# Trunk groups of one block and three, and PSUM operands for the expert rows of the last two blocks

**Profiler page.** One profiled execution on the slowest core, in us unless ns is written; L12 is line 12 of the kernel. 1 busy time (PEld: TensorE's weight loads), 2 busy tenths in 40 slices (PEclk: granted clock), 3 DMA queues, 4 the chain that ended last, 5 costly groups with the idle time before them and its releaser, 6 DMA issues. The chain is left out here.

```text
span 2066.4 us, 17787 instructions
## 1 busy us (share of the span) xinstructions
PE 1251.2 (61%) x4342; PEld 810.3 (39%) x4342; DVE 1419.2 (69%) x3044; ACT 372.6 (18%) x916; POOL 1222.3 (59%) x1092
## 2 busy tenths in 40 slices
PE   7899889465566477886767866644433333443333
PEld 6588777342343233664545544422211111111111
DVE  1214322799889977877766677889888985665666
ACT  4421122011123232221112111111110110000101
POOL 0000000576556777766767776777777777777775
PEclk9899999777778688997988978777766666777677
DMA  6233222799878899998999998999999999999997
GB/s 222 82 123 123 102 92 103 293 364 323 281 261 309 319 357 348 355 347 331 401 331 381 355 400 323 352 321 340 329 322 340 339 323 338 387 370 334 336 376 308
DMA packets 165981, 621.92 MB, mean 301 GB/s; under 512 B 23184, under 2 KB 23440, under 8 KB 156944
## 3 DMA queue, kind: packets, MB, share of 16 engines
q0 software_dynamic: 147456, 536.94, 70.7%
q1 hardware_dynamic: 18448, 84.06, 10.9%
HBM read 618.83 MB, written 2.10 MB: 300 GB/s over the span
## 5 line engine op out<-in xcount | busy, mean ns | idle before, releaser
L484 PE MATMUL bank<-rows,diag 128*128 128x512 f32 x1024 | 548.2, 684 | 617.6 <-ACT diag L911 435.7
L1551 POOL DMA_INDIRECT rows<-in_u_experts,stage_u x512 | 605.7, 1183 | 227.4 <-issue 133.8
L1551 POOL DMA_INDIRECT rows<-in_v_experts,stage_v x512 | 589.9, 1152 | 217.5 <-issue 137.8
L1218 DVE CUSTOM_DVE_ANT_0 rows<-rows,t_cur 128x1024 f32<-128x1024 f32 x512 | 607.0, 1225 | 88.4 <-DMA rows<-in_u_experts,stage_u 82.3
L484 PEld LDWEIGHTS bank<-rows,diag 128*128 128x128 f32 x1024 | 211.3, 218 | 919.2 <-issue 383.8
L1235 DVE SCALAR_TENSOR_TENSOR h_sb<-rows,pick_w,h_sb 128x1024 f32<-128x1024 f32 x256 | 329.3, 1286 | 142.0 <-DMA rows<-in_v_experts,stage_v 135.2
L1544 POOL COPY stage_u<-expert 128x16 uint32 (+1 forms) x32 | 13.8, 432 | 383.5 <-DVE expert L1324 383.4
L562 PE MATMUL bank<-a_t,w_ring 128*128 128x256 f32 x768 | 175.6, 389 | 8.9 <-DVE a_t L1184 4.8
L562 PEld LDWEIGHTS bank<-a_t,w_ring 128*128 128x128 f32 x768 | 149.9, 196 | 34.6 <-issue 14.2
L548 PE MATMUL bank<-w_ring,a_t 128*128 128x256 f32 (+1 forms) x704 | 151.5, 377 | 2.8 <-DVE a_t L1184 2.5
L548 PEld LDWEIGHTS bank<-w_ring,a_t 128*128 128x128 f32 x704 | 132.1, 193 | 23.3 <-issue 6.7
(11 more groups left out here) (146 smaller groups left out, 1205.3 us busy)
## 6 DMA issues: line engine op xcount, KB each, us to landing
w_ring<-in_w SPq DMA_DIRECT2D x70, 1024.0 KB, 7.0
rows<-in_u_experts,stage_u POOLq DMA_INDIRECT x512, 6.2
rows<-in_v_experts,stage_v POOLq DMA_INDIRECT x512, 6.2
w_ring<-in_w SPq DMA_DIRECT2D x4, 576.0 KB, 5.5
h_sb<-in_x SPq DMA_DIRECT2D x4, 512.0 KB, 5.9
out<-h_sb SPq DMA_DIRECT2D x4, 512.0 KB, 6.5
w_ring<-in_w SPq DMA_DIRECT2D x2, 640.0 KB, 8.6
rows<-in_mem SPq DMA_DIRECT2D x2, 512.0 KB, 14.4
```

What stands on the lines that cost most here:

```text
L484: ins = pe.matmul(banks[SUM_BANK + i][:, :], diag[:, nth_pick, :], rows[:, s, i * 512:(i + 1) * 512], start=start, stop=stop)
L1218: nc.vector.tensor_tensor_reduce(out=rows[:, s, :], in0=rows[:, s, :], in1=t_cur[:, :], scale=1.0, scalar=0.0, op0=ALU.mult, op1=ALU.add, ...
L1551: nc.gpsimd.indirect_dma_start(rows[:, s, :], None, table[0], bass.IndirectOffsetOnAxis(ap=stage[:, k:k + 1], axis=0)).then_inc(row_in[s], 16)
```

**Starting point.**

| what | value |
|---|---|
| time, median of 3 | 2090.2 us |
| profiled execution: its own time, its span | 2068.68 us, 2066.4 us |
| TensorE matmul busy | 1251.2 us (61%) |
| VectorE busy | 1419.2 us (69%) |
| ScalarE busy | 372.6 us (18%) |
| GpSimd busy | 1222.3 us (59%) |
| moved by DMA | 621.92 MB, mean 301 GB/s |
| granted TensorE clock, mean | 0.806 of full speed |

**Task.**

```python
def reference(x, mem, ...):
    a = rmsnorm(h, g_mix)
    h = h + hybrid_mixer(a, ...)
    a = rmsnorm(h, g_xattn)
    h = h + memory_cross_attention(a, rmsnorm(mem, g_mem), ...)
    a = rmsnorm(h, g_ffn)
    h = h + peer_ffn(a, w_pq, sub_keys, u_experts, v_experts)
    return rmsnorm(h, g_final)

def peer_ffn(a, w_pq, sub_keys, u_experts, v_experts):
    q = (t @ w_pq).reshape(T, 8, 2, 128)
    s = jnp.einsum('thpd,pkd->thpk', q, sub_keys)
    top_s, top_i = lax.top_k(s, 16)
    cand = top_s[:, :, 0, :, None] + top_s[:, :, 1, None, :]
    best_s, best_c = lax.top_k(cand.reshape(T, 8, 256), 16)
    expert = i1 * 128 + i2          # of the chosen pairs
    gate = jax.nn.softmax(best_s, axis=-1)
    act = gelu(einsum('thkd,td->thk', u_experts[expert], t))
    return einsum('thk,thkd->td', gate * act, v_experts[expert])
```

**Modification.** The groups become (0) and (1, 2, 3). With three blocks in a group its buffers grow, so the ring of weights gets three slots, and the scratch space is halved by laying several temporaries over other buffers. The first group's two first memory products stand in its one block. The places of the plan follow the sizes of the groups; the last group now has 16 late choices of pairs. As `loop_from` is eight heads into the last group, it is 16 instead of 24: all of block 1 runs in the last group's choice, and blocks 2 and 3 after it in loops. For these two blocks the dots read the tokens from PSUM (banks 0 and 1) and VectorE's sums are kept in PSUM (banks 2 and 3), cleared ahead and added to `h_sb` at the end of the block.

```diff
-GROUPS = ((0, 1), (2, 3))
+GROUPS = ((0,), (1, 2, 3))
...
-W_SLOTS = 4
+W_SLOTS = 3
+MEM_FIRST = 1 if len(GROUPS[0]) == 1 else 2
...
-SCRATCH = 3840
+SCRATCH = 1920
...
-        out += memory[:1] + [(g, "uq", 0), (g, "uq", 1), (g, "ukv", 0)] + memory[1:]
+        out += memory[:MEM_FIRST] + [(g, "uq", 0), (g, "uq", 1), (g, "ukv", 0)] + memory[MEM_FIRST:]
...
-             + ["gap"] + ["x"] * (XH * nb) + ["gap"] + ["add"] * 4 + ["gap"] * 2 + ["choose"] * (4 * PH))
-    return kinds + ["late"] * PH if g == len(GROUPS) - 1 else kinds
+             + ["gap"] + ["x"] * (XH * nb) + ["gap"] + ["add"] * 4 + ["gap"] * 2 + ["choose"] * ((nb + 2) * PH))
+    return kinds + ["late"] * (PH * (nb - 1)) if g == len(GROUPS) - 1 else kinds
...
-    places = [[(g, i, SHARES[kind]) for i, kind in enumerate(places_of(g))] for g in range(len(GROUPS))]
+    def share(g, kind):
+        return SHARES[kind] * (len(GROUPS[g]) / 2 if kind in ("mp", "add") else 1)
+
+    places = [[(g, i, share(g, kind)) for i, kind in enumerate(places_of(g))] for g in range(len(GROUPS))]
...
-    out = {(g + 1, i): (h, GROUPS[g][1]) for g in range(last) for h, i in enumerate(LATE)}
+    out = {(g + 1, i): (h, GROUPS[g][1]) for g in range(last) if len(GROUPS[g]) == 2 for h, i in enumerate(LATE)}
     first = places_of(last).index("late")
-    out.update({(last, first + h): (h, GROUPS[last][1]) for h in range(PH)})
+    out.update({(last, first + j * PH + h): (h, b) for j, b in enumerate(GROUPS[last][1:]) for h in range(PH)})
     return out
+
+
+def key_slot(h, b):
+    blocks = next(g for g in GROUPS if b in g)
+    j = b - blocks[0]
+    return 1 + h + PH * (j - 1) if j else 0
...
-        banks = [ctx.enter_context(nc.psum_tensor(f"bank{k}", [P, 512], F32)) for k in range(8)]
+        psum = ctx.enter_context(nc.psum_tensor("psum", [P, 8, 512], F32))
+        banks = [psum[:, k, :] for k in range(8)]
+        t_psum = psum[:, 0:2, :].rearrange("p a b -> p (a b)")
+        h_psum = psum[:, 2:4, :].rearrange("p a b -> p (a b)")
...
-        mp = cut(GMAX, QR + KVR + ROPE)
-        lora_t = cut(5, P)
+        mp = mix[:, :, D - (QR + KVR + ROPE):]
+        lora_t = probs[:, 1:3, :].rearrange("p a b -> p (a b)")[:, 0:5 * P].rearrange("p (c n) -> p c n", c=5)
...
-        ret_qk = cut(3, 2 * RD)
-        ret_qk_t = cut(2, 2 * RD)
-        ret_s = cut(2, RD)
-        ret_kz = cut(2, RD)
         ret_gate = cut(3, RD)
-        ret_e = cut(RD)
+        flat = probs[:, :, :].rearrange("p a b -> p (a b)")
+        ret_qk = flat[:, 0:6 * RD].rearrange("p (a b) -> p a b", a=3)
+        ret_s = flat[:, 6 * RD:8 * RD].rearrange("p (a b) -> p a b", a=2)
+        ret_kz = flat[:, 8 * RD:10 * RD].rearrange("p (a b) -> p a b", a=2)
+        ret_e = flat[:, 10 * RD:11 * RD]
+        ret_qk_t = probs_t[:, :, 256:512]
...
             def expert_step(head, b, step):
 
+                tokens = t_psum if b * PH >= loop_from else t_cur[:, :]
+                sums = h_psum if b * PH >= loop_from else h_sb[:, b, :]
...
-                    nc.vector.tensor_tensor_reduce(out=rows[:, s, :], in0=rows[:, s, :], in1=t_cur[:, :], scale=1.0,
+                    nc.vector.tensor_tensor_reduce(out=rows[:, s, :], in0=rows[:, s, :], in1=tokens, scale=1.0,
...
-                    nc.vector.scalar_tensor_tensor(h_sb[:, b, :], rows[:, s, :], pick_w[:, k:k + 1], h_sb[:, b, :],
+                    nc.vector.scalar_tensor_tensor(sums, rows[:, s, :], pick_w[:, k:k + 1], sums,
                                                    ALU.mult, ALU.add).then_inc(dve_used, 1)
...
             def take_sum(b):
 
                 dve.wait_ge(pe_used, PE_ROWS + (b + 1) * PH * PE_ROWS)
+                if b * PH >= loop_from:
+                    link(nc.vector.tensor_tensor(h_sb[:, b, :], h_sb[:, b, :], h_psum, ALU.add))
...
+                tokens = t_psum if b * PH >= loop_from else t_cur[:, :]
+                if b * PH >= loop_from:
+                    link(nc.vector.memset(h_psum, 0.0))
+                link(nc.vector.scalar_tensor_tensor(tokens, h_sb[:, b, :], rstd[:, n:n + 1], g_rows[:, :],
                                                     ALU.mult, ALU.mult), t_ready)
...
-                    choose_keys(h, blocks[1], 1 + h)
-                    hook(g)
-            for _ in range(PH):
+                    for b in blocks[1:]:
+                        choose_keys(h, b, key_slot(h, b))
+                        hook(g)
+            for _ in range(PH * (len(GROUPS[-1]) - 1)):
                 hook(len(GROUPS) - 1)
```

More of the change, by code:

```diff
@@ L185 @@
 assert UNROLL * 2 * TOPK % ROWS == 0
-assert all(len(g) == 2 for g in GROUPS)
+assert all(len(g) <= 2 for g in GROUPS[:-1])
 class Head:
@@ L351, in cut @@
                                 **dict(zip(names, shape)))
-        mp = cut(GMAX, QR + KVR + ROPE)
-        lora_t = cut(5, P)
+        mp = mix[:, :, D - (QR + KVR + ROPE):]
+        lora_t = probs[:, 1:3, :].rearrange("p a b -> p (a b)")[:, 0:5 * P].rearrange("p (c n) -> p c n", c=5)
         k_cat = cut(H, QK)
         q_cat = cut(H, QK)
-        q_t = scratch[:, GMAX * (QR + KVR + ROPE):][:, 0:H * P].rearrange("p (h n) -> p h n", h=H)
+        q_t = scratch[:, 0:H * P].rearrange("p (h n) -> p h n", h=H)
         rot_a, rot_b = probs_t[:, 0, 0:256], probs_t[:, 1, 0:256]
@@ L365, in build_trunk @@
         ret_in = cut(3, 4 * RD)
-        ret_qk = cut(3, 2 * RD)
-        ret_qk_t = cut(2, 2 * RD)
-        ret_s = cut(2, RD)
-        ret_kz = cut(2, RD)
         ret_gate = cut(3, RD)
-        ret_e = cut(RD)
+        flat = probs[:, :, :].rearrange("p a b -> p (a b)")
[4 more added lines that the diff above has]
+        ret_qk_t = probs_t[:, :, 256:512]
         at[0] = 0
         xq_t = cut(2, 2, GMAX * P)
[L375 to L379, removed]
+        rest = probs_t[:, 0, 0:2 * KEYS].rearrange("p (a b) -> p a b", a=2)
+        square = flat[:, 0:D]
+        key_s = sb("key_s", [P, 1 + PH * (GMAX - 1), 2, TOPK])
+        key_i = sb("key_i", [P, 1 + PH * (GMAX - 1), 2, TOPK], U32)
         hit = sb("hit", [P, 2, TOPK, TOPK])
@@ L611, in _ @@
                 for j, b in enumerate(blocks):
-                    if g == 0:
-                        memory_product(j)
+                    if g == 0 and j == 0:
+                        for n in range(MEM_FIRST):
+                            memory_product(n)
                     pe.wait_ge(lora_normed.sem, b + 1)
@@ L659, in _ @@
                             turn_over(tl, lambda c: probs[:, i % (LAG + 1), c * P:(c + 1) * P], b + 1)
-                        if g == 0 and b == blocks[-1] and h < 2 * XH - 2:
-                            memory_product(h + 2)
+                        if g == 0 and b == blocks[-1] and h < 2 * XH - MEM_FIRST:
+                            memory_product(h + MEM_FIRST)
                         if h > LAG:
@@ L988, in _ @@
                          lora_std)
-                    if g == 0:
-                        empty_memory(j)
+                    if g == 0 and j == 0:
+                        for n in range(MEM_FIRST):
+                            empty_memory(n)
                     for i, n in ((0, 3), (1, 2)):
@@ L1030, in _ @@
                             empty(tl, probs_t[:, i % 2, 0:(b + 1) * P], tl.ap[:, 0:(b + 1) * P])
-                        if g == 0 and b == blocks[-1] and h < 2 * XH - 2:
-                            empty_memory(h + 2)
+                        if g == 0 and b == blocks[-1] and h < 2 * XH - MEM_FIRST:
+                            empty_memory(h + MEM_FIRST)
                         if h < H:
@@ L1126, in _ @@
                         gates(h - 1, blocks[0])
-                        for _ in range(3):
+                        for _ in range(nb + 1):
                             hook(g)
-            for _ in range(PH):
+            for _ in range(PH * (len(GROUPS[-1]) - 1)):
                 hook(len(GROUPS) - 1)
@@ L1249, in hook @@
                     h, b = late[(g, place[0])]
-                    choose_pairs(h, b, 1 + h)
+                    choose_pairs(h, b, key_slot(h, b))
                 place[0] = place[0] + 1 if (g, place[0] + 1) in plan else 0
@@ L1267, in expert_tokens @@
                 n = norm_no[("ffn", b)]
-                link(nc.vector.scalar_tensor_tensor(t_cur[:, :], h_sb[:, b, :], rstd[:, n:n + 1], g_rows[:, :],
+                tokens = t_psum if b * PH >= loop_from else t_cur[:, :]
+                if b * PH >= loop_from:
+                    link(nc.vector.memset(h_psum, 0.0))
+                link(nc.vector.scalar_tensor_tensor(tokens, h_sb[:, b, :], rstd[:, n:n + 1], g_rows[:, :],
                                                     ALU.mult, ALU.mult), t_ready)
```

**Forecast.** Taken as bound by expert-row gathers (DMA 0.94 to 0.96 busy). Terms 235 + 95 + 575 + 435 + 741 + 15 = 2096 us against a span of 2066, less 10 us for SBUF traffic: 2110 us on the median of 2090, range 2040 to 2170.

**Outcome.** The edit cost 0.87% of the run time.

The kernel after the change takes 2104.84 us (median of 4 runs, 2104.5 to 2111.86), the kernel before 2088.82 us (median of 4): a ratio of 1.0087, 95% interval 1.0059 to 1.0115. It is slower by 0.9%.

A forecast was written before the change was run, and what follows sets the result against it.

The forecast's parts named there:

- the early start of the gathers: Start of the kernel: first gathers of expert rows 140 us earlier, paid back by idle DMA in the three-block trunk.
- the long trunk: Three blocks of trunk beside 7 heads of block 0: TensorE 374 plus 112 us, stage 575 us, DMA idle some 150.
- the 410 us of DMA work: Beside the three-block trunk: what block 0's 7 heads, at 46 us each, and the weights want of the DMA.
- The start: Before the first gathers: 77 us fixed plus a one-block trunk of about 149 us; gathers begin near 235 us.
- Block 0's choice: First group's choice, ahead of the three-block trunk: about 95 us.
- The last choice: Choice for group two, with 24 heads' blocks instead of 16: VectorE 354.6 to about 405 us, stage 400 to about 435.
- The loop and the PSUM operands: Last two blocks: 16 heads at 46 us, 741 us; VectorE does not set the pace; 10 us off for easier SBUF traffic.
- the rest: The last term of the prediction's sum, after the loop: 15 us.
- The strongest way to the other side: Three-block trunk at TensorE's busy sum, 490 us, without idle time; kernel about 2030 us. Chance of faster by over 0.2%: 0.32.

**Why the prediction was right, and where its terms were wrong.**

The prediction was 2110 us, slower, on the argument that the early start of the gathers is paid back by idle DMA in the long trunk. The kernel took 2104.84 us against 2088.82 (ratio 1.0087). The direction came out as forecast, and so did the reason for the loss: too little row work beside the long trunk. That the total came within about 5 us was luck, as two errors of over 100 us in the sum cancelled.

**The main cause of the outcome.** The change has two halves of nearly equal size and opposite sign. The new groups alone, with all operands in SBUF, take 2207.88 us, 6.1% more than the kernel before (1.057 to 1.0652). With the rows' operands of the last two blocks in PSUM that comes back to 0.9%, since GpSimd's gathers, which set the pace of the loop at the end, take 0.95 us and not 1.16. The old groups with the PSUM operands take 2033.47 us, 2.2% less than before.

**Why the groups cost time.** As predicted, the first choice comes earlier: at 244 us and not 366. But until the loop starts only 16 heads' rows are done instead of 24. With the groups alone the loop starts at 1428 us against 1679 us, 251 us earlier, and takes 784 us against 378, 406 us more; the difference, 155 us, is the difference of the two traces (130 us by the medians, 2207.88 against 2077.68). Less row work fits beside the trunk because TensorE sets the trunk's pace. Three blocks of trunk with about 7 heads beside them take 606 us, TensorE 518 us busy, with a DMA share of 0.66. The kernel before ran two blocks of trunk in 662 us beside 12 heads at a share of 0.93. With the row work moved out of the three-block trunk, that trunk still took 484 us, and the kernel 2312.1 us in its single run: overlapping them is worth about 200 us, but the trunk alone takes longer than the 410 us of DMA work that the prediction put beside it.

**The shorter weight ring is not the cause.** In the old groups, three slots gave a ratio of 0.9759 and four slots 0.978, with intervals that overlap almost wholly. In the long trunk of the kernel after TensorE waits for weights for 7.3 us of 606.

**The start.** The prediction took a one-block trunk for 149 us behind 77 us of fixed work, which makes 226 us, and wrote 235 us for the first gathers; the first choice starts at 246 us. It forecast a start 140 us earlier, and 120 came (366 to 246 us). Block 0's choice was put at 95 us and took 98.

**The long trunk.** Put at 575 us, it took 606. The mechanism held, and the term that was too small is TensorE's work for the trunk itself. The prediction scaled it from 249 us for two blocks to 374 us for three, but read it in a window (700 to 1290 us) that began 114 us into the stage and ran 42 us past its end; the whole stage of the kernel before has 285 us of it (482 less 197 for the heads). Three blocks took 415 us (518 less 103). The seven heads were put at 112 us of TensorE and took 103. To this sum of some 490 us the prediction added 85 us, and TensorE was idle for 88. So VectorE's row operations between softmax steps did not lengthen the stage beyond what was allowed. The DMA's idle time there was put at some 150 us and came to about 206 (a share of 0.66 of 606 us).

**The last choice.** Put at 435 us, it took 484. Both the base and the increment were too small. The base of 400 us and 354.6 us of VectorE came from a window (1290 to 1690 us) that left out the first 42 us of the stage; the whole stage is 431 us with 380.85 us of VectorE. The eight more heads' choices were put at some 50 us of VectorE and 35 us of time; VectorE went up by 64 us to 445, 92% of the stage, and the time by 53 us.

**The loop and the PSUM operands.** This is the step that was wrong in its mechanism. The prediction called the loop bound by the DMA, as its share is 0.94 to 0.96, priced 16 heads at 46 us, and gave the PSUM operands 10 us in all, since VectorE does not set the pace. VectorE indeed does not, and its instructions are no faster with a PSUM operand. But the DMA did not set it either. GpSimd did, as it issues the gathers: with the new groups and SBUF operands its gather instruction takes 1.16 us, and in the last block of 394 us GpSimd is busy for 300 us and spends 85 us more between its instructions without waiting for another engine. The kernel before shows the same, with 1.11 to 1.13 us for a gather. With one operand of each VectorE row operation in PSUM the gather takes 0.95 us, a block of the loop 330 to 337 us instead of 390 to 394, and the DMA moves 400 GB/s instead of 343. The saving over two blocks is 117 us in the traces and 103 us by the medians, ten times the term.

What holds GpSimd is shown by halves, and then gather by gather. With only the dots' tokens in PSUM the u gather fell from 1173 to 984 ns and the v gather to 1061, and the kernel took 2135.58 us; with only the sums in PSUM the v gather fell from 1155 to 984 ns and the u gather to 1142, and it took 2152.75 us. In the last block with the new groups and SBUF operands, 104 of 251 gathers began while VectorE still had 0.2 us or more to run of an instruction that reads two SBUF operands; they took 1.48 us in the mean and mostly ended 0.81 us after it, while the 71 that began under no long VectorE instruction took 0.94 us. With the operands in PSUM 166 of 250 began so under an instruction that reads one SBUF operand; they took 0.94 us in the mean, and none over 1 us. A busy DMA is no rival: beside the trunk, at a DMA share of 0.66 and with SBUF operands, the gathers took 1.16 us too. The Trainium skill states the rule, in "SBUF — State Buffer", section "Who interferes with whom": a VectorE instruction with two SBUF inputs contends with a GpSimd instruction that reads SBUF, and one with at most one SBUF input, outside the two-port modes, does not. These four kernels and the gathers one by one agree with that rule.

**How the errors cancelled.** The prediction's terms without the operands add up to a span of 2096 us; the kernel with the groups alone has 2220.8. The trunk, the last choice and the loop were priced 27, 49 and 43 us too low against it, and the start and the first choice 12 us; the rest was priced 6 us too high. Against these 125 us stands the operands' gain, put at 10 us and worth 111 us in the span (2220.8 to 2109.6).

**The strongest way to the other side** was a three-block trunk at TensorE's busy sum of 490 us with no idle time. It did not come about: TensorE was busy for 518 us there, and idle for 88 more, of which some 39 us were waits for ScalarE and 36 for VectorE.

**What to carry to other kernels.**

Starting a transfer-bound phase earlier pays only if the stage that then runs beside it can still feed it: count the transfer work that each stage of compute carries, not only when the first transfer starts. Where GpSimd issues the gathers, look at its own line before calling a loop bound by the DMA: if its busy time and the small gaps between its instructions fill the stretch, with next to no wait for another engine, the mean length of the gather is the number to lower. Keeping one of the two tensor operands of VectorE's long instructions in PSUM lowered it here, with no change in VectorE's own time, and it pays without the new groups (2033.47 us against 2077.68). When a stage's cost is read from a trace, take the window from where the stage begins to where it ends: two of the prediction's terms were short because their windows were not.

**What the runs showed of the hardware.**

- A DMA share of 0.94 to 0.96 was not full. The loop moved 343 GB/s at a share of 0.94 with operands in SBUF, and 400 GB/s at 1.00 to 1.01 with them in PSUM. The Trainium skill, "Perfetto Trace Analysis", section What "DMA-bound" means, counts a track of the issuing engine that is solid with DMA slices as a bound of its own, apart from the DMA engines. Here GpSimd's track was not solid: gathers filled 293 of the 394 us of a block, with its own gaps of some 0.35 us between them, and it set the pace all the same.
- GpSimd's gather of 128 rows took 0.94 to 0.96 us in the mean with one SBUF operand on VectorE's side, and 1.11 to 1.17 us with two. One by one, it took 0.94 us, or, if it began while VectorE was running an instruction that reads two SBUF operands, mostly until 0.81 us after that instruction's end (98 of 104 gathers over 1 us in the last block with SBUF operands). Its copies of 16 indices fell too: 402 to 511 ns with SBUF operands and 203 to 206 ns with PSUM operands, in the last block.
- The dots' gain and the sums' gain may not quite add. The last block of the loop took 394 us with SBUF operands, 355 with the dots' tokens in PSUM, 364 with the sums and 337 with both: 39 and 30 us against 57, by one trace each. With both, the DMA share reaches 1.00, and GpSimd waits 15 us for slots of the ring that VectorE and TensorE still use, where it waited 2. By the kernels' times the difference (3.3 and 2.5 points against 5.2) is within the intervals.
- The same loop was slower with the groups alone than before the change, 390 and 394 us a block against 378, with gathers of 1155 and 1173 ns against 1109 and 1128. More of them began with 0.2 us or more of a VectorE instruction with two SBUF operands still to run: 104 of 251 in the last block, against 92 of 248 before. The runs don't say why they did; the traces are of one of the fastest executions of the kernel before and of the slowest of the other, so it may be no more than the spread of the runs.
